# Hybrid decoder layer on eight cores: ScalarE issues the weight write-backs, some in later periods, and the norms are reordered

## The diff under test

Write-backs: SyncE issues none; ScalarE issues them from within its own program, after its work on the last chunk that used the tile (w_out's at the next second norm, six w_down tiles together). `back` changes for five w_in tiles (2 to 3), the four w_out tiles (1 to 2), every second w_down tile (2 to 3) and two of eleven w_gate tiles (1 to 2): 17 more casts in place of reloads. First period: the reciprocal root of the first norm is computed on ScalarE (it was on GpSimd), its transposes use four banks (two before), and GpSimd's first casts follow the landings of x. Second norm: its steps are reordered in the first period with two banks; the last copy to vT (and to uT in the first period) is split in halves, and the first matmul group starts on the first half. In the last period ScalarE computes the final norm's reciprocal root as well. In the gate and up stage of the second period the next first norm comes one or two chunks later.

```diff
--- before.py
+++ after.py
@@ -22,7 +22,6 @@
 NW = 12
-LAG = 3
 WSLOT = 2048
@@ -224,14 +223,14 @@
     yield from at("mx", 3)
+    yield from at("n2s", 1)
     yield from at("op", 2)
-    yield from at("n2s", 1)
+    yield from at("n2q", 2)
     yield from at("n2b", 0)
-    yield from at("n2q", 2)
+    yield from at("n2b", 1)
+    yield from at("n2s", 2)
     yield from at("op", 3)
     yield from at("n2q", 3)
-    yield from at("n2b", 1)
-    yield from at("n2s", 2)
     yield from at("n2b", 2)
@@ -311,7 +310,7 @@
                 put(2 * s + 6, "x", t + 1, s)
-            first = (9, 12, 14, 17)[s]
+            first = (11, 13, 16, 18)[s] if t == 1 else (9, 12, 14, 17)[s]
             put(first, "n1q", t + 1, s)
@@ -374,7 +374,8 @@
             copies += a * b
-        back = {"in": 1 + (IN_W.index(ti) < 5 if mat == "in" else 0), "down": 2, "up": 1 + ti % 3}.get(mat, 1)
+        late_in = mat == "in" and IN_W.index(ti) < 5
+        back = {"in": 3 if late_in else 1, "out": 2, "down": 2 + ti % 2, "up": 1 + ti % 3, "gate": 1 + (ti % 4 == 3)}[mat]
         stream.append((src[:, o:o + a * b], a, b, copy_at[mat, ti], use <= back, use == back))
@@ -489,6 +490,7 @@
         a_fA, a_fB, a_fC, a_fX, a_eb = sem("a_fA"), sem("a_fB"), sem("a_fC"), sem("a_fX"), sem("a_eb")
+        a_n1h, a_n2h, a_e1, a_r1, a_ef, a_rf = sem("a_n1h"), sem("a_n2h"), sem("a_e1"), sem("a_r1"), sem("a_ef"), sem("a_rf")
         a_gs, a_ktok, a_e2, a_r2 = sem("a_gs"), sem("a_ktok"), sem("a_e2"), sem("a_r2")
@@ -557,6 +559,13 @@
+        def n1_bank(t, s):
+            return s if t == 0 else s % 2
...
+        def n2_bank(t, s):
...
+            return 2 if t == 0 and s % 2 == 1 else 1
...
@@ -564,7 +573,7 @@
             if kind == "n1q" and t == 0:
-                return (0, 2, 2, 2)[step[2]]
+                return (0, 1, 2, 4)[step[2]]
             if kind == "in" and t == 0:
@@ -620,17 +629,19 @@
                     e.wait_ge(v_n1, n_s(t, s))
-                    if s >= 2:
+                    if s >= 2 and t > 0:
                         e.wait_ge(a_n1, n_s(t, s - 2))
...
                         e.wait_ge(v_down, n_dadd(t - 2, 1, 1, 0))
-                    norm_T(ubf[s % 2], s % 2, p_n1)
+                    norm_T(ubf[s % 2], n1_bank(t, s), p_n1)
                 elif kind == "in":
...
                     if name == IN_CH[0]:
-                        e.wait_ge(a_n1, n_s(t, 3))
+                        if t == 0:
+                            e.wait_ge(a_n1h, 1)
+                        e.wait_ge(a_n1, n_s(t, 3 if t > 0 else 2))
                     free = bank_free(t, name)
@@ -646,6 +657,8 @@
                         for kc in range(KC):
+                            if t == 0 and name == IN_CH[0] and kc == 4:
+                                e.wait_ge(a_n1, n_s(t, 3))
                             m = e.matmul(ps[bank], lhsT=w[:, kc, c0:c0 + P], rhs=uT[:, kc, :], start=(kc == 0), stop=(kc == KC - 1))
@@ -794,15 +807,18 @@
                     e.wait_ge(v_n2, n_s(t, s))
-                    if s > 0:
+                    if s > 0 and t > 0:
                         e.wait_ge(a_n2, n_s(t, s - 1))
+                    elif s > 1:
+                        e.wait_ge(a_n2, n_s(t, s - 2))
                     e.wait_ge(v_st, n_kv(t, 3 if t == 0 else min(s + 1, 3), 1))
-                    norm_T(ubf[s % 2], 1, p_n2)
+                    norm_T(ubf[s % 2], n2_bank(t, s), p_n2)
                 elif kind == "gu":
...
                     if c == 0:
-                        e.wait_ge(a_n2, n_s(t, 3))
+                        e.wait_ge(a_n2, n_s(t, 2))
+                        e.wait_ge(a_n2h, t + 1)
                         e.wait_ge(v_t1, n_s(t, 3))
@@ -817,11 +833,23 @@
                         for kc in range(KC):
+                            if c == 0 and not up and kc == 4:
+                                e.wait_ge(a_n2, n_s(t, 3))
                             m = e.matmul(ps[bank], lhsT=w[:, kc, cols(c % 2)], rhs=vT[:, kc, :], start=(kc == 0), stop=(kc == KC - 1))
...
         def _(e):
+            written = set()
...
+            def write_back(*tiles):
+                for j in tiles:
+                    _, a, b, at, _, back = stream[j]
+                    if back and j not in written:
+                        written.add(j)
+                        e.wait_ge(*landing(j))
+                        e.dma_start(out=scr_d[:, at:at + a * b], in_=wsl[j % NW][:, 0:a * b]).then_inc(d_wb[j % NW], 16)
...
@@ -848,14 +876,23 @@
                         free = (qtT, ktT)[s // 2][:, 2 * (s % 2):2 * (s % 2) + 2, :]
-                        square(xt[xb][:, s, :], free.rearrange("p h t -> p (h t)"), 4 * s, a_q1)
+                        e.activation(out=free.rearrange("p h t -> p (h t)"), in_=xt[xb][:, s, :], func=AF.Square, scale=1.0 / 32, accum_out=stat[:, 4 * s:4 * s + 1]).then_inc(a_q1, 1)
+                        e.wait_ge(a_q1, s + 1)
+                        e.activation(out=stat[:, 4 * s + 1:4 * s + 2], in_=stat[:, 4 * s:4 * s + 1], func=AF.Ln, bias=EPS).then_inc(a_e1, 1)
+                        e.wait_ge(a_e1, s + 1)
+                        e.activation(out=stat[:, 4 * s + 1:4 * s + 2], in_=stat[:, 4 * s + 1:4 * s + 2], func=AF.Exp, scale=-0.5).then_inc(a_r1, 1)
                     else:
...
                     e.wait_ge(p_n1, n_s(t, s))
-                    e.activation(out=uT[:, :, cols(s)], in_=psb(s % 2), func=AF.Copy).then_inc(a_n1, 1)
+                    src = psb(n1_bank(t, s))
+                    if t > 0 or s < 3:
+                        e.activation(out=uT[:, :, cols(s)], in_=src, func=AF.Copy).then_inc(a_n1, 1)
+                    else:
+                        e.activation(out=uT[:, 0:4, cols(s)], in_=src[:, 0:4, :], func=AF.Copy).then_inc(a_n1h, 1)
+                        e.activation(out=uT[:, 4:8, cols(s)], in_=src[:, 4:8, :], func=AF.Copy).then_inc(a_n1, 1)
                 elif kind == "in":
@@ -879,6 +916,12 @@
                         e.activation(out=akT[:, P:5 * P], in_=src, func=AF.Identity, bias=bk).then_inc(a_ak, 1)
+                    if ch == "ak" or h % 2 == 1:
+                        write_back(w_in_at(t, in_tile(name)))
+                    if ch == "hi":
+                        write_back(w_in_at(t, 9))
+                elif kind == "dn" and step[4:] == (5, 1):
+                    write_back(*[w_down_at(t, step[2], ti) for ti in range(6)])
                 elif kind == "fx":
@@ -927,11 +970,24 @@
                     e.wait_ge(v_down, n_dadd(t, 0, s // 2, s % 2))
-                    square_half(xt[xb][:, s, :], ubf[s % 2], 0, 32 + 4 * s)
+                    n = 32 + 4 * s
+                    first = square_half(xt[xb][:, s, :], ubf[s % 2], 0, n)
+                    if t == NT - 1:
+                        first.then_inc(a_ef, 1)
+                        e.wait_ge(a_ef, 3 * s + 1)
+                        e.activation(out=stat[:, n + 3:n + 4], in_=stat[:, n:n + 1], func=AF.Identity, bias=EPS).then_inc(a_ef, 1)
                     e.wait_ge(v_down, n_dadd(t, 1, s // 2, s % 2))
-                    square_half(xt[xb][:, s, :], ubf[s % 2], 1, 32 + 4 * s).then_inc(a_qf, 1)
+                    square_half(xt[xb][:, s, :], ubf[s % 2], 1, n).then_inc(a_qf, 1)
+                    if t == NT - 1:
+                        e.wait_ge(a_ef, 3 * s + 2)
+                        e.wait_ge(a_qf, n_s(t, s))
+                        e.activation(out=stat[:, n + 1:n + 2], in_=stat[:, n + 2:n + 3], func=AF.Ln, bias=stat[:, n + 3:n + 4]).then_inc(a_ef, 1)
+                        e.wait_ge(a_ef, 3 * s + 3)
+                        e.activation(out=stat[:, n + 1:n + 2], in_=stat[:, n + 1:n + 2], func=AF.Exp, scale=-0.5).then_inc(a_rf, 1)
                 elif kind == "n2q":
+                    if step[2] == 0:
+                        write_back(*[w_out_at(t, i) for i in range(N_OUT)])
                     s = step[2]
@@ -950,7 +1006,12 @@
                     e.wait_ge(p_n2, n_s(t, s))
-                    e.activation(out=vT[:, :, cols(s)], in_=psb(1), func=AF.Copy).then_inc(a_n2, 1)
+                    src = psb(n2_bank(t, s))
+                    if s < 3:
+                        e.activation(out=vT[:, :, cols(s)], in_=src, func=AF.Copy).then_inc(a_n2, 1)
+                    else:
+                        e.activation(out=vT[:, 0:4, cols(s)], in_=src[:, 0:4, :], func=AF.Copy).then_inc(a_n2h, 1)
+                        e.activation(out=vT[:, 4:8, cols(s)], in_=src[:, 4:8, :], func=AF.Copy).then_inc(a_n2, 1)
                 elif kind == "cva":
@@ -961,6 +1022,8 @@
                     e.activation(out=carry[:, c, :], in_=src[:, T - 2:T], func=AF.Copy).then_inc(a_cy, 1)
+                    if c % 2 == 1:
+                        write_back(w_gu_at(t, c // 2, 0), w_gu_at(t, c // 2, 1))
                 elif kind == "cvb":
@@ -991,7 +1054,10 @@
                     ready, done, nw, n = (g_r1, v_n1, 0, 4 * s + 1) if kind == "n1s" else (a_r2, v_n2, 1, 16 + 4 * s + 1)
-                    e.wait_ge(ready, n_s(t, s))
```

(26 more changed lines are left out.)

## The computation

```python
def reference(x, ...):                     # x (8, 4096, 1024) float32
    u = rmsnorm(h, norm_mix_w[l])
    proj = u @ w_in[l]                     # 1024 x 2816
    ...                                    # HGRN2 heads (chunks of 64) and windowed attention
    mix = jnp.concatenate([o_hg, o_att], axis=-1)
    h = h + mix @ w_out[l]                 # 1024 x 1024
    v = rmsnorm(h, norm_ffn_w[l])
    gate = causal_depthwise_conv(v @ w_gate[l], conv_w[l], conv_b[l])   # 1024 x 2816
    h = h + (jax.nn.silu(gate) * (v @ w_up[l])) @ w_down[l]             # 2816 x 1024
    return rmsnorm(h, final_norm_w)
```

## Baseline

| | |
|---|---|
| time of three runs | 1550.71, 1599.72, 1737.55 us (median 1599.72) |
| the profiled execution | 1547.51 us |
| its span, slowest of 8 cores | 1546.0 us (the others from 1537.2) |
| TensorE matmuls | 1467.6 us busy, 95% of the span, mean granted clock 0.987 |
| VectorE, ScalarE, GpSimd | 906.5 (59%), 810.0 (52%), 213.6 us (14%) |
| DMA queues | 39.1% (SyncE's) and 21.7% (GpSimd's) of the 16 engines' span, mean 170 GB/s |
| chain that ended last | TensorE 85%, DMA 9%, issue 2% |
| DMA share by stretch | 1.02 from 100 to 150 us, 0.64 from 200 to 300, 0.59 from 500 to 700, 0.51 from 1000 to 1500 |

### Profiler output for the unedited kernel

The page is one execution under the profiler, slowest core; times in us unless marked ns, Lnnn a source line. Parts: engine busy times, 40 slices in busy tenths (PEclk is TensorE's granted clock), DMA queues, the critical chain, the costliest instruction groups (busy, mean ns, idle before and its releaser), DMA issues.

```text
span 1546.0 us, 27153 instructions; the slowest of 8 cores (1537.2 to 1546.0 us)
## 1 busy us (share of the span) xinstructions
PE 1467.6 (95%) x8374; PEld 706.4 (46%) x8534; DVE 906.5 (59%) x1545; ACT 810.0 (52%) x1573; POOL 213.6 (14%) x440
## 2 busy tenths in 40 slices
PE   5869979998999999999999999999999999999997
PEld 2434434443444444444454444544444444444443
DVE  2566644575655775557655675566665576555752
ACT  5654545454654557445573556645565455744431
POOL 4301103021030211101020010201102020110100
PEclk9989999999999999999999999999999999999999
DMA  9999994499745974338532574328642295433741
GB/s 189 222 225 200 200 231 107 85 237 293 170 138 139 279 262 143 103 115 280 165 116 89 197 253 137 103 76 269 219 146 67 95 320 167 144 103 120 235 123 55
DMA packets 73868, 263.53 MB, mean 170 GB/s; under 512 B 8192, under 2 KB 8320, under 8 KB 73600
## 3 DMA queue, kind: packets, MB, share of 16 engines
q1 hardware_dynamic: 54720, 193.61, 39.1%
q0 software_dynamic: 19008, 68.17, 21.7%
HBM read 258.60 MB, written 41.94 MB: 194 GB/s over the span
## 4 chain that ended last, share of the span: by engine, by line
PE 85%; DMA 9%; issue 2%; ACT 1%; DVE 1%; POOL 1%; SPq 0%; DVEq 0%; POOLq 0%; ACTq 0%
PE ps L820 35%; PE ps L778 19%; PE ps L649 12%; PE ps L792 7%; DMA wsl<-w_in 5%; PE ps L645 4%; DMA xt<-x 2%; PE ps L613 2%; DMA wsl<-wscr 2%; PE ps L677 1%; PE ps L694 1%; DMA out<-xt 1%; PE ps L734 1%; PE ps L758 1%; PE ps L641 1%
## 5 line engine op out<-in xcount | busy, mean ns | idle before, releaser
L820 PE MATMUL ps<-shared,wsl 128*128 128x512 bf16 x2753 | 612.4, 381 | 10.7 <-DVE actT L1093 5.4
L820 PEld LDWEIGHTS ps<-shared,wsl 128*128 128x128 bf16 x2816 | 275.1, 98 | 336.0 <-issue 14.6
L778 PE MATMUL ps<-wsl,actT 128*128 128x512 bf16 x1376 | 319.5, 379 | 1.7
L960 ACT ACTIVATE shared<-ps,csts 128x512 f32<-128x512 f32 x176 | 136.6, 776 | 256.4 <-PE ps L820 256.2
L649 PE MATMUL ps<-uT,wsl 128*128 128x512 bf16 x1062 | 242.7, 384 | 12.6 <-DMA wsl<-wscr 7.7
L1083 DVE SCALAR_TENSOR_TENSOR shared<-ps,csts,shared 128x511 f32<-128x511 f32 x176 | 131.5, 747 | 113.4 <-ACT carry L963 113.4
L778 PEld LDWEIGHTS ps<-wsl,actT 128*128 128x128 bf16 x1408 | 132.5, 98 | 141.8 <-issue 1.7
L649 PEld LDWEIGHTS ps<-uT,wsl 128*128 128x128 bf16 x1088 | 105.0, 99 | 143.2 <-issue 26.1
L1085 DVE SCALAR_TENSOR_TENSOR shared<-ps,csts,shared 128x510 f32<-128x510 f32 x176 | 131.8, 749 | 18.7 <-DVE shared L1083 0.5
L999 DVE SCALAR_TENSOR_TENSOR ubf<-xt,stat,nw3s 128x1024 bf16<-128x1024 f32 x64 | 82.2, 1284 | 95.7 <-POOL stat L1117 58.4
L910 ACT ACTIVATE Sbf<-Sst 128x512 bf16<-128x512 f32 x64 | 39.9, 624 | 117.2 <-DVE Sst L1053 117.2
(11 more groups left out here) (120 smaller groups left out, 1640.4 us busy)
## 6 DMA issues: line engine op xcount, KB each, us to landing
wsl<-wscr SPq DMA_DIRECT2D x304, 512.0 KB, 5.2
wscr<-wsl SPq DMA_DIRECT2D x47, 512.0 KB, 11.5
xt<-x POOLq DMA_DIRECT2D x28, 512.0 KB, 7.9
out<-xt POOLq DMA_DIRECT2D x28, 512.0 KB, 8.4
wsl<-w_up POOLq DMA_DIRECT2D x21, 512.0 KB, 25.0
wsl<-w_down POOLq DMA_DIRECT2D x20, 512.0 KB, 8.9
wsl<-w_in POOLq DMA_DIRECT2D x16, 512.0 KB, 27.5
wsl<-w_gate POOLq DMA_DIRECT2D x11, 512.0 KB, 28.8
```

What stands on the lines that cost most here:

```text
L778: m = e.matmul(ps[bank], lhsT=actT[:, c, cols(s)], rhs=w[:, fc, :], start=(c == 0), stop=(c == NFC - 1))
L820: m = e.matmul(ps[bank], lhsT=w[:, kc, cols(c % 2)], rhs=vT[:, kc, :], start=(kc == 0), stop=(kc == KC - 1))
L960: e.activation(out=cA[c % 2], in_=src, func=AF.Identity, scale=convw[:, c, 2:3], bias=convb[:, c:c + 1])
```

## Expected

TensorE is busy 95% of the span, so only early low-load stretches, with DMA full, can give time back. Sum: 1547.5 - 9 - 2 - 3 - 2 - 0.5 + 3 = 1534 us, range 1516 to 1560.

## Measured

Change in run time: +0.51%.

The kernel after takes 1555.21 us (median of 20 runs), the one before 1551.14 us (median of 20 in turn with it). The ratio is 1.0051, 95% interval [1.0029, 1.0073]: slower by half a per cent, where 1534 us was forecast. In some executions of either kernel a pair of neighbouring cores has a mean granted clock of 0.965 to 0.975 instead of about 0.988 and ends some 15 to 30 us later; the ratio counts four of these for the kernel after (1570 to 1572 us), and the 14 lowest times of each kernel, which hold none of the four, have means of 1554.1 and 1549.8 us, a ratio of 1.0027.

A forecast was written before the change was run, and what follows sets the result against it.

The forecast's parts named there:

- 9 of the 10 us back: From 200 to 230 us, where SyncE stands behind a w_in cast's landing before its reload: 9 of 10 idle us regained.
- 2 us of clock: Same stretch, 200 to 230 us, clock 0.93: 2 us expected back from the clock.
- The cost of slots held until the write-back lands: Slots held for ScalarE's later write-back may lengthen the full stretch at 322 us, TensorE idle 5.5 us, by 3 us.
- The strongest case for the other side, 1570 us: First two periods: slots free 11.5 us late, casts fall behind in gate and up phase while DMA is full; 1570 us.
- The 17 more casts: Named as standing against the gains, beside the held slots; no size of its own given.
- "3 us" from the second norm: From 60 to 113 us: reordered second norm, two banks and halves, saves some 3 of TensorE's 18 idle us.
- "2 us" from the first root: At the head: ScalarE's reciprocal root saves about 2 of the 16 us idle in the first 20.
- The end gains half a microsecond: At the end of the kernel: a gain of 0.5 us.

## Afterwards

### Why the prediction was wrong

The forecast was 1534 us, in a range of 1516 to 1560. The measured 1555.21 us lies in the range, but the kernel became half a per cent slower instead of about one per cent faster: the sign was wrong, and it would have been further off without a gain of 4 us at the end that the prediction did not have.

The main cause: ScalarE issues a gate or up tile's write-back only after the last chunk that uses the tile, so the slot is still being copied when GpSimd comes to fill it again, and GpSimd's queue also carries the reciprocal root of the next first norm. On the profiled core GpSimd stood 57.0 us for write-backs from 113 to 215 us (19.4 before). Through the root and VectorE, whose product for the gated activation (actT) comes behind the norm's scaling, TensorE waited 7.5 to 8.5 us in the first gate and up stage, on each core, and the stage took 89.7 us instead of 79.3 on the mean of the cores. With the issue given back to SyncE and all else kept, this wait went to zero and the cores at full clock (a mean granted clock of at least 0.975) ended at 1533.6 us on the mean instead of 1546.0. With the root alone moved off GpSimd they ended at 1532.8, though GpSimd still stood 37.7 us and more for write-backs. With ScalarE issuing 6.9 us earlier they ended at 1535.6. In each of the three the stage is back at 79.1 to 79.3 us on these cores.

Point by point:

- "9 of the 10 us back" at 200 to 230 us, and 2 us of clock: right on the profiled cores. TensorE is busy 30.0 of 30 us there (20.0 before), at a clock of 1.00 (0.93). On the mean of the eight cores the stretch between the first two gate and up stages became 8.8 us shorter, clock included. The reason was half of it. Moving the issue alone and moving the periods alone each remove this stall (29.8 and 29.9 of 30 us), so either would have been enough.
- The cost of slots held until the write-back lands was the step that failed. The prediction saw it, but put it at 3 us, and in the second period. In the first period, where it had put nothing, it measured 10.5 us: 8.0 of waiting on actT, and the rest presumably through the clock, which fell to 0.87 to 0.91 from 160 to 200 us. The second gate and up stage became 4.2 us longer, 3.2 of them waits on actT (5.8 against 2.6 us on the mean of the cores). With SyncE issuing the write-backs 3.5 us of this wait were left, so only 2.3 us of it go back to ScalarE's issues. The reason for the low price is that it asked only whether the tile would come in time for TensorE. It did, in the kernel after. What it did not ask is what else stands behind the cast in GpSimd's program. The strongest case for the other side, 1570 us, named the late slots in the right periods, but the same wrong path, casts falling behind.
- The 17 more casts, named as a cost: no net cost. With the later periods alone the cores at full clock ended 5.5 us before those of the kernel before. The stretch up to the second gate and up stage is 11.7 us shorter there, and that stage 8.9 us longer, with a wait on actT of 6.7 to 13.1 us.
- "3 us" from the second norm and "2 us" from the first root: not there in the sum. The first gate and up weight load starts at 113.5 us on the mean of the eight cores before (111.4 to 117.8) and at 113.2 us after (112.0 to 114.6). TensorE is busy more of 60 to 113 us (38.5 against 34.9 us), at a lower clock (0.79 against 0.84). With the issue alone moved to ScalarE and the norms as before it starts at 115.6 us, so the norms may have gained some 2 us that ScalarE's issues cost; no run had the norms alone, and this is not shown.
- "The end gains half a microsecond": right for the chain that it had in view, and nine times too small for the end. From the last down matmul to the start of the last scaling it is 2.36 us (1545.10 to 1547.46) against 2.85 (1535.16 to 1538.01). The other 4 us come from GpSimd's drain. With the last root in its program GpSimd began to drain at the very end and held the core for 4.2 to 4.5 us after the last output had landed; with the root on ScalarE this is 0.3 us. The same split shows in all eight kernels: 4.1 to 4.5 us in the three where GpSimd computes the last root, 0.3 in the five where ScalarE does. The prediction did not have this term; that it went in the kernel's favour was luck.

Put together, from the weight loads of the gate and up matmuls in the two profiled executions, mean of the eight cores (each number rounded by itself):

| stretch | before, us | after, us | difference |
|---|---|---|---|
| start to the first gate and up stage | 113.5 | 113.2 | -0.4 |
| first gate and up stage | 79.3 | 89.7 | +10.5 |
| from there to the second | 117.6 | 108.8 | -8.8 |
| second gate and up stage | 81.3 | 85.5 | +4.2 |
| from there to the end of the third | 183.9 | 187.6 | +3.7 |
| to the last load of the eighth | 915.9 | 916.0 | +0.1 |
| from there to the end | 49.4 | 44.9 | -4.5 |
| whole span | 1540.9 | 1545.7 | +4.8 |

The 3.7 us in the fifth row were not taken apart; with the later periods alone this stretch takes 183.7 us, and with the issue alone moved 188.3.

The time as measured also holds something else. With the write-backs back on SyncE the cores at full clock gained 9.3 us on the kernel before, yet the time of the slowest core was 1.010 times as long. A forecast by the chain of one core would have missed that as well.

### What to carry to other kernels

Before work is delayed that another engine waits for, read that engine's program past the wait: the price is what stands behind it in the queue (here 0.8 us of arithmetic that a whole pipeline needs), not only the transfer that it guards. Small operations on the critical path do not belong in the queue of an engine that blocks on slots, or the slots should be asked for after them. A copy out of a buffer is better issued when its data has landed than when its last reader is done; 6.9 us earlier was enough here in the first period, but the second lost more than before, so the whole span is to be looked at and not the one stall. And look at what each engine does last: a core is done when its slowest engine has drained, and here the last 0.9 us of GpSimd's arithmetic stood near the very end, and the drain behind it cost over 4 us.

### What the runs showed of the hardware

GpSimd takes long to end its program: the drain behind its last instruction takes 8.4 us in the three kernels where this is a small arithmetic operation, and 9.4 to 11.1 us in the five where it is the issue of an output store, against 1.4 us on VectorE and 0.2 to 0.7 us on ScalarE in the same executions. Why it takes so long no run shows. It costs nothing when GpSimd's last work lies some 90 us before the end, and over 4 us when it lies in the last 9.

Pairs of neighbouring cores can spend the first gate and up stage, from some 8 us after its start, at a granted clock of 0.81, while the other pair of the same die runs at full clock. In the profiled execution with SyncE's write-backs, cores 4 and 0 (windows, columns as before):

```profile
115.00:240.00 125.00, 125.00 (x529) 54.01 (x527) 66.88 (x113) 58.48 (x109) 15.56 (x31) 0.82 0.85 163
240.00:280.00 40.00, 40.00 (x268) 19.17 (x267) 16.51 (x41) 18.05 (x25) 12.84 (x25) 0.81 0.68 138
```

```profile
115.00:240.00 125.00, 124.10 (x672) 58.98 (x684) 72.83 (x134) 71.41 (x126) 26.22 (x49) 0.98 0.99 193
240.00:280.00 40.00, 39.33 (x261) 19.50 (x265) 23.04 (x37) 15.59 (x33) 4.36 (x11) 1.00 0.57 117
```

Core 4 is busy without a break and gets through 529 matmuls (527 weight loads) where core 0 does 672 (684); it ends at 1564.0 us, core 0 at 1536.4. In the four profiled executions that have such a pair the clock falls on both of its cores at 121 to 123 us and is back at 1.00 at 282 to 285 us, 161.0 to 162.3 us later (on one of the eight cores with a gap in it), though the kernels differ. Cores 5 to 7 of the same die had mean clocks of 0.972, 0.991 and 0.991. By core pair and run, a mean clock of 0.965 to 0.975 turned up in 4 of 80 cases for the kernel after and 1 of 80 for the kernel before, but in 9 of 24 with SyncE's write-backs, 4 of 16 with the root on ScalarE, 6 of 16 with the earlier issue, 13 of 44 with GpSimd asking later, 4 of 16 with the issue alone on ScalarE and 1 of 24 with the later periods alone. Why it comes more often in some is open: the four that lose nothing in the first gate and up stage all have it often, but so has one that stalls there (issue alone on ScalarE), and no run took this apart.

The Trainium skill, page "TensorE: Matmul & The Clock Gate", "Part 1: The HAM clock gate", describes a peak-current limiter that takes a whole die to 13/16 of the clock (0.81) once a third core of it runs dense matmuls, for as long as the load lasts. The level agrees with the 0.81 of these rows, and one execution of the kernel after agrees in whole: all four cores of one die had a mean of 0.811 to 0.812 and spans of 1804.9 to 1809.0 us. The rows above don't agree: all eight cores run dense matmuls, most of the time at 1.00, and what falls is a pair, for some 162 us and no longer, while its load goes on.
